# Hybrid encoder block on eight cores: fp32 expert weights through a three-slot SBUF ring with casts on chip, in place of bf16 copies in DRAM

### What does this kernel compute?

```python
def rms_norm(x, g):
    return x * lax.rsqrt(jnp.mean(x * x, axis=-1, keepdims=True) + EPS) * g

def expert_choice_ffn(h, w_router, w_gate, w_up, w_down):
    b, s, d = h.shape                         # 16, 2048, 1024
    cap = max(1, CAPACITY_FACTOR * s // N_EXPERTS)   # 256
    aff = jax.nn.softmax(jnp.einsum("bsd,de->bse", h, w_router).astype(jnp.float32), axis=-1)
    top_val, top_idx = lax.top_k(jnp.swapaxes(aff, 1, 2), cap)
    xg = jax.vmap(lambda hb, ib: hb[ib])(h, top_idx)
    hid = jax.nn.silu(jnp.einsum("becd,edf->becf", xg, w_gate)) * jnp.einsum("becd,edf->becf", xg, w_up)
    ye = jnp.einsum("becf,efd->becd", hid, w_down) * top_val[..., None].astype(h.dtype)
    return jax.vmap(lambda yb, ib: jnp.zeros((s, d), yb.dtype).at[ib.reshape(-1)].add(yb.reshape(-1, d)))(ye, top_idx)

def reference(x, p, ...):
    h = rms_norm(x, norm1_g)
    z = jnp.einsum("bsd,dk->bsk", h, w_in)           # 3584 columns
    gates = jax.nn.sigmoid(z[..., c3:] + b_gate)
    y_conv = conformer_conv(z[..., :c1], z[..., c1:c2], ...)   # GLU, 31-tap depthwise conv, LayerNorm, silu, 512 -> 1024
    y_pool = multiscale_pool(z[..., c2:c3], w_pool, pool_scale)
    merged = gates[..., :D_MODEL] * y_conv + gates[..., D_MODEL:] * y_pool
    x = x + jnp.einsum("bsd,de->bse", merged, w_out)
    x = x + expert_choice_ffn(rms_norm(x, norm2_g), w_router, w_exp_gate, w_exp_up, w_exp_down)
    g = jax.nn.sigmoid(jnp.einsum("bsd,de->bse", rms_norm(x, norm3_g), w_ple_gate) + b_ple_gate)
    x = x + g * rms_norm(jnp.einsum("bsq,qd->bsd", p, w_ple), ple_norm_g)
    return rms_norm(x, final_g)
```

### What does the change do?

The bf16 copies in DRAM are gone. The sync queue reads the fp32 weights in chunks of 1 MB (two groups of 128 rows, 12 chunks an expert, 192 in all) into three SBUF tiles of [128, 2, 1024] fp32. Each chunk is cast into the bf16 weight tile by ScalarE (the first 24, and every third after that) or VectorE (the others). The first 24 casts, two experts, stand in ScalarE's program ahead of the top-k results; the others stand one after each of the 8 hidden-block steps and the 4 output steps of an expert. The next chunk into a slot waits for that slot's cast. The cast of a chunk waits for the last read of its place in the weight tile, matrix by matrix, and TensorE waits for the casts where it waited for the loads.

```diff
@@ -30,6 +30,7 @@
 NTT = TOK // 128
 NS3 = 6
 SKEW = 5
+NSTG = 3
 
 
 class Bump:
@@ -89,7 +90,6 @@
     X1 = dram("x1_scr", [TOK, D], F32, "Internal")
     H2 = dram("h2_scr", [TOK, D], BF16, "Internal")
     ACC = dram("acc_scr", [TOK, D], F32, "Internal")
-    W16 = [dram("w16_%d" % m, [NE, D, D], BF16, "Internal") for m in range(3)]
     W32 = (w_eg, w_eu, w_ed)
 
     ARENA = 206 * K
@@ -178,6 +178,7 @@
     ti = em.take("ti", [32, CAP], U32)
     tif = em.take("tif", [32, CAP], F32)
     idxf = em.take("idxf", [128, 2, 32], F32)
+    stg = [em.take("stg%d" % i, [128, 2, D], F32) for i in range(NSTG)]
     wtop = Bump(nc, base, 186 * K, 206 * K)
     Wpg = wtop.take("Wpg", [128, 8, D], BF16)
     Wple = wtop.take("Wple", [128, 2, D], BF16)
@@ -203,17 +204,46 @@
     sem = {}
     for name in (
         "identf colpk identb wrl bplel g1l g2l wcol wpooll woutl wpgl wplel pgl fgl wa accz "
-        "xa0 xa1 xa2 xc0 xc1 xc2 xc3 x1st0 x1st1 h2st0 h2st1 cv0 cv1 cv2 cv3 "
+        "xa0 xa1 xa2 xc0 xc1 xc2 xc3 x1st0 x1st1 h2st0 h2st1 "
         "setup rowsq rowsd rowrs hb trA hTa hTd z v sgt ua ud zu vz pl "
         "dg cvp cb sq stp m2 vr rd ln tt ca "
         "gc yc gp gates sgc sgp m1 m2c mg wo x1a csq csd crs h2 tr2 h2T rt rmax sm ex aff "
-        "we0 we1 we2 we3 we4 we5 xg0 xg1 sc0 sc1 sc2 sc3 "
+        "we0 we1 we2 wca wcd xg0 xg1 sc0 sc1 sc2 sc3 "
         "tra affT tk tif trx idx tv trg xgTa xgTd hg hu sge hid dn yea yed "
         "g3f fx0 fx1 fx2 fx3 fx4 fx5 fa0 fa1 fa2 fa3 fa4 fa5 fp0 fp1 fp2 fp3 fp4 fp5 "
         "os0 os1 os2 os3 os4 os5 fsq frs h3 pbf tr3 tr4 h3T pT pg pe gt e1 esq ers e1g x3a x3 osq ors ot"
     ).split():
         sem[name] = stack.enter_context(nc.semaphore("s_" + name))
     C = sem
+
+
+
+    FIRST = 24
+
+    def cast_on_act(n):
+        return n < FIRST or n % 3 == 2
+
+    def casts(n, act):
+
+        return sum(cast_on_act(i) == act for i in range(n + 1))
+
+    def cast_done(n):
+        return (C["wca"], casts(n, True)) if cast_on_act(n) else (C["wcd"], casts(n, False))
+
+    def cast_target(n):
+        return WE[n // 12 % 2][n % 12 // 4][:, n % 4 * 2:n % 4 * 2 + 2, :]
+
+    def cast_waits(e, n):
+
+        e.wait_ge(C["we%d" % (n % NSTG)], 16 * (n // NSTG + 1))
+        if n >= 24:
+            x_, m = n // 12 - 2, n % 12 // 4
+            if m == 0:
+                e.wait_ge(C["hg"], 8 * (x_ + 1))
+            elif m == 1:
+                e.wait_ge(C["hu"], 8 * (x_ + 1))
+            else:
+                e.wait_ge(C["dn"], 8 * (x_ + 1))
 
 
     def sync_prog(e):
@@ -261,17 +291,16 @@
         for j in range(2):
             e.wait_ge(C["x1st%d" % j], 256)
             e.wait_ge(C["h2st%d" % j], 256)
-        for c in range(4):
-            e.wait_ge(C["cv%d" % c], 12 * 32)
-        for x_ in range(NE):
-            sl = x_ % 2
-            if x_ >= 2:
-                e.wait_ge(C["dn"], 8 * (x_ - 1))
-            for m in range(3):
-                src = W16[m][x_].rearrange("(k p) f -> p k f", p=128)
-                e.dma_start(out=WE[sl][m][:], in_=src).then_inc(C["we%d" % (3 * sl + m)], 16)
-
-
+        for n in range(12 * NE):
+            if n >= NSTG:
+                e.wait_ge(*cast_done(n - NSTG))
+            m, kp = n % 12 // 4, n % 4
+            src = W32[m][n // 12, kp * 256:(kp + 1) * 256, :].rearrange("(k p) f -> p k f", p=128)
+            e.dma_start(out=stg[n % NSTG][:], in_=src).then_inc(C["we%d" % (n % NSTG)], 16)
+
+
+        e.wait_ge(C["wca"], casts(12 * NE - 1, True))
+        e.wait_ge(C["wcd"], casts(12 * NE - 1, False))
         e.wait_ge(C["dn"], 8 * NE)
         e.wait_ge(C["hid"], 8 * NE)
         e.wait_ge(C["yea"], 4 * NE)
@@ -302,17 +331,6 @@
         e.dma_start(out=wr[:], in_=w_router.rearrange("(j p) e -> p j e", p=128)).then_inc(C["wrl"], 16)
         e.dma_start(out=bple_row[:], in_=b_ple).then_inc(C["bplel"], 16)
 
-        conv_pos = [0]
-
-        def copy_weights(n):
-
-            for c in range(conv_pos[0], conv_pos[0] + n):
-                x_, m = c // 3, c % 3
-                for hh in range(2):
-                    r = slice(hh * 512, (hh + 1) * 512)
-                    e.dma_start(out=W16[m][x_, r, :], in_=W32[m][x_, r, :], max_dma_last_dim=2048).then_inc(C["cv%d" % (c % 4)], 16)
-            conv_pos[0] += n
-
         for s in range(NSEQ):
             if s > 0:
                 e.wait_ge(C["gates"], 64 * s)
@@ -325,18 +343,9 @@
                     e.dma_start(out=Wpool[:, g, :], in_=w_pool[g, :, :]).then_inc(C["wpooll"], 16)
                 for k in range(8):
                     e.dma_start(out=Wout[:, k, :], in_=w_out[k * 128:(k + 1) * 128, :]).then_inc(C["woutl"], 16)
-            for b in range(NBLK):
-                e.wait_ge(C["ud"], 2 * (NBLK * s + b + 1))
-                copy_weights(2)
             e.wait_ge(C["zu"], 16 * (s + 1))
             for k in range(8):
                 e.dma_start(out=WA[:, k, :], in_=w_in[k * 128:(k + 1) * 128, 1536:3584]).then_inc(C["wa"], 16)
-            for b in range(NBLK):
-                e.wait_ge(C["cb"], 4 * (NBLK * s + b + 1))
-                copy_weights(2)
-            for b in range(NBLK):
-                e.wait_ge(C["mg"], 8 * (NBLK * s + b + 1))
-                copy_weights(2)
 
         def gather(x_):
             sl = x_ % 2
@@ -593,21 +602,27 @@
                 bk, free = ring.claim(C["sge"], n + 1)
                 e.wait_ge(*free)
                 if f == 0:
-                    e.wait_ge(C["we%d" % (3 * sl)], 16 * (x_ // 2 + 1))
+                    e.wait_ge(C["wca"], casts(12 * x_ + 3, True))
+                    if x_ >= 2:
+                        e.wait_ge(C["wcd"], casts(12 * x_ + 3, False))
                 for k in range(8):
                     r = e.matmul(psf(bk), lhsT=Wg[:, k, fs], rhs=xgT[:, k, :], start=(k == 0), stop=(k == 7))
                 r.then_inc(C["hg"], 1)
                 bk, free = ring.claim(C["hid"], n + 1)
                 e.wait_ge(*free)
                 if f == 0:
-                    e.wait_ge(C["we%d" % (3 * sl + 1)], 16 * (x_ // 2 + 1))
+                    e.wait_ge(C["wca"], casts(12 * x_ + 7, True))
+                    if x_ >= 2:
+                        e.wait_ge(C["wcd"], casts(12 * x_ + 7, False))
                 for k in range(8):
                     r = e.matmul(psf(bk), lhsT=Wu[:, k, fs], rhs=xgT[:, k, :], start=(k == 0), stop=(k == 7))
                 r.then_inc(C["hu"], 1)
             if x_ + 1 < NE:
                 turn(x_ + 1)
             e.wait_ge(C["hid"], 8 * (x_ + 1))
-            e.wait_ge(C["we%d" % (3 * sl + 2)], 16 * (x_ // 2 + 1))
+            e.wait_ge(C["wca"], casts(12 * x_ + 11, True))
+            if x_ >= 2:
+                e.wait_ge(C["wcd"], casts(12 * x_ + 11, False))
             for q in range(4):
                 n = 4 * x_ + q
                 for h in range(2):
@@ -787,6 +802,17 @@
             bk, _ = ringbank.claim(None, 0)
             e.wait_ge(C["tra"], i4 + 1)
             e.activation(out=affT[:, i4 * 512:(i4 + 1) * 512], in_=psf(bk)[0:32, :], func=AF.Copy).then_inc(C["affT"], 1)
+
+        def cast(n):
+            cast_waits(e, n)
+            e.activation(out=cast_target(n), in_=stg[n % NSTG][:], func=AF.Copy).then_inc(C["wca"], 1)
+
+        def cast_step(n):
+            if FIRST <= n < 12 * NE and cast_on_act(n):
+                cast(n)
+
+        for n in range(FIRST):
+            cast(n)
         ringbank.claim(None, 0)
         bk, _ = ringbank.claim(None, 0)
         e.wait_ge(C["trx"], 2)
@@ -812,6 +838,7 @@
                 if n >= 2:
                     e.wait_ge(C["hid"], n - 1)
                 e.activation(out=sge[n % 2][:], in_=psf(bk), func=AF.Silu).then_inc(C["sge"], 1)
+                cast_step(12 * x_ + f + 16)
             if x_ + 1 < NE:
                 turned(x_ + 1)
             for q in range(4):
@@ -825,6 +852,7 @@
                 if n == 0:
                     e.wait_ge(C["tv"], 1)
                 e.activation(out=ye[n % 2][:, 0:512], in_=psf(bk), func=AF.Copy, scale=tvT[:, hh, s_ * 16 + x_: s_ * 16 + x_ + 1]).then_inc(C["yea"], 1)
+                cast_step(12 * x_ + q + 24)
 
 
         for q in range(4):
@@ -1114,6 +1142,11 @@
         e.tensor_copy(out=idxT[:], in_=idxf[:]).then_inc(C["idx"], 1)
 
 
+        def cast_step(n):
+            if FIRST <= n < 12 * NE and not cast_on_act(n):
+                cast_waits(e, n)
+                e.tensor_copy(out=cast_target(n), in_=stg[n % NSTG][:]).then_inc(C["wcd"], 1)
+
         def turned(x_):
             for kp in range(1, 4, 2):
                 ringbank.claim(None, 0)
```

### What did one profiled run look like?

The page is one execution under the profiler, slowest core; times in us unless marked ns, Lnnn a source line. Parts: engine busy times, 40 slices in busy tenths (PEclk is TensorE's granted clock), DMA queues, the critical chain, the costliest instruction groups (busy, mean ns, idle before and its releaser), DMA issues.

```text
span 2929.9 us, 27903 instructions; the slowest of 8 cores (2855.5 to 2929.9 us)
## 1 busy us (share of the span) xinstructions
PE 1949.4 (67%) x9160; PEld 886.0 (30%) x9160; DVE 1236.1 (42%) x1556; ACT 803.1 (27%) x1271; POOL 379.2 (13%) x513
## 2 busy tenths in 40 slices
PE   3556868775553786777610049899898999467765
PEld 1222323332221332333300024444444444122221
DVE  2337644443234764333389942112111122145555
ACT  2221123443321112344300012121111121156564
POOL 2000000000000100000000012222121222123332
PEclk9778989998777898898855569999999999688787
DMA  8989997777699999999970016777676777756662
GB/s 165 134 98 127 106 110 143 141 130 115 135 117 172 127 127 116 151 149 146 142 203 0 0 29 161 205 175 208 166 194 187 190 203 164 152 124 151 155 160 75
DMA packets 211915, 406.52 MB, mean 139 GB/s; under 512 B 10816, under 2 KB 113984, under 8 KB 211520
## 3 DMA queue, kind: packets, MB, share of 16 engines
q0 software_dynamic: 128352, 188.57, 49.9%
q1 hardware_dynamic: 83424, 216.18, 25.0%
HBM read 450.65 MB, written 192.94 MB: 220 GB/s over the span
## 4 chain that ended last, share of the span: by engine, by line
PE 32%; DMA 25%; DVE 20%; issue 10%; ACT 8%; POOL 3%; DVEq 1%; ACTq 0%; SPq 0%; POOLq 0%
PE ps L407 11%; DMA acc_scr<-ye,idxT 10%; DMA xg<-h_scr,idxT 6%; PE ps L460 5%; DMA xtA<-x 3%; DMA x_scr<-x1t 3%; DVE ti L1102 3%; DVE affT L1104 3%; PE ps L617 3%; DVE tv L1100 3%; PE ps L635 2%; DMA h_scr<-h2t 2%; PE ps L580 2%; PE ps L514 2%; DMA WA<-w_in 1%
## 5 line engine op out<-in xcount | busy, mean ns | idle before, releaser
L407 PE MATMUL ps<-hT,WA 128*128 128x512 bf16 x1792 | 416.5, 390 | 69.2 <-DVE hT L980 48.3
L460 PE MATMUL ps<-vpad,dg 128*128 128x512 bf16 x992 | 236.1, 402 | 95.2 <-DVE dg L953 95.2
L407 PEld LDWEIGHTS ps<-hT,WA 128*128 128x128 bf16 x1792 | 178.5, 100 | 297.7 <-issue 101.8
L598 PE MATMUL ps<-xgT,we 128*128 128x512 bf16 x1024 | 246.4, 384 | 11.0 <-ACT ye L827 9.8
L605 PE MATMUL ps<-xgT,we 128*128 128x512 bf16 x1024 | 243.1, 380 | 0.0
L617 PE MATMUL ps<-we,hidT 128*128 128x512 bf16 x1024 | 230.8, 387 | 1.2 <-DVE hidT L1136 1.2
L1136 DVE TENSOR_TENSOR hidT<-ps,sge 128x512 bf16<-128x512 f32 x128 | 87.5, 691 | 262.6 <-PE ps L605 253.9
L635 PE MATMUL ps<-Wpg,h3T 128*128 128x512 bf16 x512 | 169.1, 490 | 38.0 <-DVE pT L1180 38.0
L370 POOL DMA_INDIRECT acc_scr<-ye,idxT x64 | 101.2, 1581 | 624.2 <-DVE ye L1149 323.2
L1149 DVE TENSOR_SCALAR ye<-ps,tvT 128x512 f32<-128x512 f32 x64 | 48.1, 751 | 295.9 <-DMA acc_scr<-ye,idxT 196.1
L460 PEld LDWEIGHTS ps<-vpad,dg 128*128 128x128 bf16 x992 | 100.3, 102 | 232.1 <-issue 128.4
(11 more groups left out here) (146 smaller groups left out, 2536.7 us busy)
## 6 DMA issues: line engine op xcount, KB each, us to landing
we<-w SPq DMA_DIRECT2D x48, 2048.0 KB, 30.2
w<-w_exp_gate POOLq DMA_DIRECT2D x32, 1024.0 KB, 46.0
w<-w_exp_up POOLq DMA_DIRECT2D x32, 1024.0 KB, 45.3
w<-w_exp_down POOLq DMA_DIRECT2D x32, 1024.0 KB, 48.2
xtA<-x SPq DMA_DIRECT2D x40, 512.0 KB, 13.2
x_scr<-x1t SPq DMA_DIRECT2D x32, 512.0 KB, 17.4
x<-x_scr SPq DMA_DIRECT2D x32, 512.0 KB, 4.7
x<-acc_scr POOLq DMA_DIRECT2D x32, 512.0 KB, 5.9
```

The source lines that it names most:

```text
L407: r = e.matmul(psf(bk), lhsT=W[:, k, c0:c0 + 128], rhs=hT[:, k, b * 512:(b + 1) * 512], start=(k == 0), stop=(k == 7))
L460: r = e.matmul(psf(bk), lhsT=dg[n % 2][:, k, :], rhs=vpad[:, i, b * 512 + k: b * 512 + k + 512], start=(k == 0), stop=(k == 30))
L598: r = e.matmul(psf(bk), lhsT=Wg[:, k, fs], rhs=xgT[:, k, :], start=(k == 0), stop=(k == 7))
```

### What were the times without the change?

| what | value |
|---|---|
| time, median of 3 runs | 2918.41 us (2904.48 to 3032.25) |
| profiled execution: own time, span of its slowest core | 2932.61 us, 2929.9 us |
| 0 to 1540 us, both sequences up to h2: share of the 16 DMA engines by 400 us stretch | 0.94, 0.75, 1.01, then 0.97 |
| 1540 to 1690 us, top-k: VectorE busy, DMA share | 143.26 us, 0.00 |
| 1760 to 2080 us, experts: TensorE, VectorE, ScalarE busy | 293.79, 63.57, 60.09 us |
| the same stretch: granted TensorE clock, DMA share, rate | 0.95, 0.73, 183 GB/s |
| 2080 to 2500 us, experts: TensorE busy, granted clock, DMA share | 382.29 us, 0.96, 0.76 |
| 2500 to 2930 us, last expert and last stage: TensorE busy, DMA share | 264.97 us, 0.55 |

### What did the forecast say?

Transfer engines were taken to set much of the first part's pace and, after the change, the experts' in place of TensorE and serial scatters. 2918 - 190 + 110 = 2838 us, 8 times in 10 within 2740 to 2950.

### Did it help?

Run time went up by 1.8%.

The changed kernel takes 2965.43 us (median of 4 runs, 2955.0 to 2972.36). Against the kernel before the ratio is 1.018, with a 95% interval of 1.011 to 1.025: about 50 us slower. Neither interval reaches 1, and neither settles whether the loss is above 2%.

A forecast was written before the change was run, and what follows sets the result against it.

The forecast's parts named there:

- a gain of 190 us in the first part: Up to 1541 us: removing the weight copies shortens waits for x tile loads, X1 and H2 stores; 190 us booked as gained.
- a loss of 110 us in the experts: Expert stage: fp32 weights make it 60.4 us an expert against 52.9, about 7.5 us more over some 14.7 experts.
- the share of three DMA hops in the chain of waits: First part: x tile loads 5.9%, X1 stores 5.2%, H2 stores 3.2%; 14.3% of 1541 us, about 220 us.
- let 150 us of them go: First part: at about 5 us a hop without the copies, some 150 of the 220 us of waits go.
- The 40 us on top: First part: less queueing of the sync queue behind the stores, and a denser TensorE, should add about 40 us of gain.
- 52.9 us an expert: Expert stage before the change: 740 us taken to hold 14 experts, so 52.9 us each.
- the 14.7 experts of my sum: Expert stage: the loss of about 7.5 us an expert was taken over some 14.7 experts, giving 110 us.
- 18.0 us of full use: Expert stage: gathers and scatters use 34.0% of the transfer engines, 18.0 us an expert, kept unchanged in the forecast.
- 42.4 us: Expert stage: fp32 weights, twice the bytes at the bf16 loads' rate, need 42.4 us of full use an expert, against 21.2.
- Top-k was untouched: Top-k: 24 MB of loads and 24 ScalarE casts fit into some 150 us of idle transfer engines, at no cost.
- The casts hide: Expert stage: casts of a few microseconds each, on two engines mostly idle there, add no time.
- The strongest way to the other side: Expert stage: casts waiting for loads hold up silu, hidT, ye; 69 us an expert, 235 us lost, 2963 us total.

### Why was the prediction wrong?

I forecast 2838 us, 2.8% faster, by a gain of 190 us in the first part (no more weight copies beside it) and a loss of 110 us in the experts (twice the weight bytes). The kernel became 1.8% slower, 2965 us. Both mechanisms were there and both sizes were off, to the same side: 85 us too much gain and 39 us too little loss.

**Main cause of the measured outcome.** In the expert stage the fp32 weights double the weight bytes. The 16 transfer engines, 0.74 busy before, then need 55.2 us of full use for an expert, where all of an expert took 49.9 us. An expert went to 59.3 us on the slowest core, the stage from 743 to 892 us (+149), more than the 105 us that the missing copies gave back in the first part. With half of each fp32 chunk read and all casts left in, the stage fell to 719 us and the kernel to 2797.9 us; with five slots for the chunks in place of three the stage still took 857 us, at a DMA share of 0.97.

**The first part: direction right, size wrong (105 us, not 190).** This is the step that failed. It took the share of three DMA hops in the chain of waits (x tile loads, X1 and H2 stores: 14.3%, about 220 us), let 150 us of them go, booked those as time gained, and added 40 us for queueing and a denser TensorE. The hops did go, and more of them: from 223 to 33 us of the chain up to top-k, an X1 store landing in 2.6 us in place of 17.4. But top-k came only 105 us earlier, and 100 us in the kernel before with only its copies removed. Of 190 us of hops, 85 were taken by other work that had run beside them: "issue" (time in which an engine waited for nothing that the profile shows) rose from 136 to 173 us, and the per-tile chain of square, scaling, table load and exponential grew as well. A share of the chain is an upper bound: when its hops vanish, the next longest path sets the pace. Halving the bytes of the x tiles moved top-k by only 11 us more. The 40 us on top rested on no row and did not come.

**The experts: direction right, too small (149 us, not 110).** Two terms were wrong and partly cancelled. The pace before was put at 52.9 us an expert, 740 us over 14 experts' loads. But the profile of the kernel before shows the last weight load issued at 2434.5 us and the stretch ran to 2500, so some 65 us without new loads were counted in; a stretch that holds loads throughout gives 49.9 us. Over the 14.7 experts of my sum that slip alone is 44 us of loss not seen. The same stretch put gathers and scatters at 18.0 us of full use; it was 15.8 before and 17.1 after. The other way, the fp32 loads with rows of 4 KB ran at 330 GB/s in full use (38.1 us an expert), not at the 297 GB/s of the bf16 loads with 2 KB rows (42.4 us). And full use is not reached: 55.2 us of it took 59.3 us. A good part of that is that a load waits for a cast that stands behind `ye` (the scaled output of an expert) and its scatter: two more slots brought an expert to 56.3 us, which gave 35 us of the stage back.

By the Trainium skill, "DMA: Bandwidth & Descriptors", section "Where 436 GB/s comes from", a core that shares its HBM stack with another gets about 358 GB/s between HBM and SBUF. The trace stays below that: 332 GB/s at a DMA share of 1.00 while the ring filled alone beside top-k, and 330 GB/s in the weights' own engine time among the experts.

**What was right.** Top-k was untouched: it starts earlier and lasts as long, with 24 chunks cast beside it. The casts hide: 1.22 us on VectorE and 1.91 us on ScalarE each, and the run with half-read chunks, which has them all, has the shortest expert stage of all. The Trainium skill, "VectorE: DVE Perf Modes", section "The perf-mode tier table (the rule you actually need)", gives 1227 ns for such an fp32 copy of 2048 elements; the trace agrees with 1220 ns. The strongest way to the other side that I named (69 us an expert, since casts held up by `ye` and its scatter delay the loads, so 2963 us) met the time by coincidence: that wait is real but two more slots took only 3 us an expert off it, not 8.6, and the 190 us of gain in that sum did not come either.

**Left open.** Whether the X1 and H2 stores still cost something in the first part was not varied; neither is left on its chain. What "issue" stands for in its 173 us is not known. Nor was it tried to place the casts away from `ye`, or to read some fp32 weights during the first part, where the engines now idle.

### What carries over to other kernels?

- Moving bytes is worth what the stage that receives them can take. Here 16 engines stood at a share of 0.75 where the work went and at nearly 1 where it came from; before moving a transfer, add its full-use time to that of the receiving stage and compare with the stage's pace.
- Take a pace from a stretch that holds the work from end to end, or from first and last start of a group; a window that runs past the last load makes the pace too slow and the loss too small.
- A share of the chain of waits is an upper bound of what its removal gives; about half of it came here. Look for the next chain in the same stretch, and book nothing that no row shows.

### What did the runs show of the hardware?

- Small transfers suffer far more than in proportion beside a flood of DRAM-to-DRAM copies: an X1 store of 512 KB landed in 17.4 us beside them and in 2.6 us without, an x tile in 13.2 and 4.5 us.
- Row length still mattered above 2 KB. A packet of the sync queue held its engine for 109 ns with 2 KB rows (0.425 x 600 us x 16 / 37525) and 187 ns with nearly all 4 KB rows (0.643 x 600 us x 16 / 33023): 1.7 times the time for 1.9 times the bytes.
- The granted clock followed TensorE's fullness on the 1.2 to 2.4 GHz scale: 0.94 at 91% busy in the experts before, 0.89 at 79% after, 0.97 at 93% with half-read chunks. So a stage that waits for bytes loses a little clock too.
